# Full rows in the third token tile, norm weights loaded by rows, first weights split in halves

**Profiler page.** How to read it: one execution, slowest core, us unless ns; L and a number is a source line. 1 busy time by engine, 2 the same in 40 slices (tenths; PEclk the granted TensorE clock), 3 DMA queues, 4 the chain that set the end, 5 groups by cost and what they waited for, 6 DMA issues and landing times.

```text
span 1328.5 us, 18308 instructions
## 1 busy us (share of the span) xinstructions
PE 1258.7 (95%) x6808; PEld 1083.8 (82%) x6808; DVE 1005.9 (76%) x1068; ACT 782.1 (59%) x798; POOL 127.0 (10%) x128
## 2 busy tenths in 40 slices
PE   7999999977989999899999999999999999999996
PEld 5899999966878677788888888887887888888885
DVE  3755556389938532588888888888889889888996
ACT  2533345543533212577777777777777777777773
POOL 4312000234520000110000000000000000000110
PEclk9999999988999989699999999999999999999999
DMA  9799952331340043399999999999999999999981
GB/s 254 239 408 400 358 185 81 125 126 64 128 154 10 33 163 126 148 386 387 387 393 383 356 389 380 357 389 380 365 383 352 391 377 358 386 368 344 398 316 39
DMA packets 179050, 374.20 MB, mean 282 GB/s; under 512 B 9697, under 2 KB 49649, under 8 KB 178990
## 3 DMA queue, kind: packets, MB, share of 16 engines
q1 hardware_dynamic: 165086, 335.89, 69.8%
q0 software_dynamic: 9536, 33.06, 6.4%
q10 hardware_dynamic: 4368, 4.47, 1.0%
HBM read 341.14 MB, written 32.25 MB: 281 GB/s over the span
## 4 chain that ended last, share of the span: by engine, by line
PE 80%; DVE 12%; issue 4%; ACT 3%; DMA 1%; SPq 0%; DVEq 0%; ACTq 0%
PE P L631 76%; DVE rstd L1537 2%; DVE w_lo L1749 2%; ACT w_hi L1305 2%; DVE regE L1544 1%; PE P L1047 1%; DVE xl L1757 1%; DVE regC L1551 1%; PE P L843 1%; DVE ring L1522 1%; DVE QS L1546 1%; PE P L648 1%; DMA regD<-in_state_pool 1%; DVE hTl L1778 0%; PE P L1014 0%
## 5 line engine op out<-in xcount | busy, mean ns | idle before, releaser
L1749 DVE TENSOR_TENSOR w_lo<-ring,w_hi 128x2048 fp32r<-128x2048 f32 x264 | 603.7, 2291 | 88.0 <-ACT w_hi L1305 87.2
L1305 ACT ACTIVATE w_hi<-ring 128x2048 fp32r<-128x2048 f32 x264 | 506.1, 1922 | 186.3 <-PE P L631 180.9
L631 PE MATMUL P<-w_hi,xh 128*128 128x512 f32 (+1 forms) x768 | 291.0, 379 | 4.2 <-DVE xl L1757 2.8
L631 PE MATMUL P<-w_hi,xl 128*128 128x512 f32 (+1 forms) x768 | 286.5, 373 | 0.0
L631 PE MATMUL P<-w_lo,xh 128*128 128x512 f32 (+1 forms) x768 | 286.3, 373 | 0.0
L631 PE MATMUL P<-uh,w_hi 128*128 128x288 f32 x656 | 198.9, 303 | 11.0 <-issue 3.7
L631 PE MATMUL P<-uh,w_lo 128*128 128x288 f32 x656 | 195.1, 297 | 0.0
L631 PE MATMUL P<-ul,w_hi 128*128 128x288 f32 x592 | 176.7, 298 | 0.0
L631 PEld LDWEIGHTS P<-w_hi,xh 128*128 128x128 f32 x768 | 145.5, 189 | 29.0 <-issue 2.9
L631 PEld LDWEIGHTS P<-w_hi,xl 128*128 128x128 f32 x768 | 145.3, 189 | 25.7
L631 PEld LDWEIGHTS P<-w_lo,xh 128*128 128x128 f32 x768 | 145.6, 190 | 23.7
(11 more groups left out here) (304 smaller groups left out, 1369.7 us busy)
## 6 DMA issues: line engine op xcount, KB each, us to landing
ring<-in_w_moe_gu SPq DMA_DIRECT2D x176, 1024.0 KB, 7.2
ring<-in_w_moe_down SPq DMA_DIRECT2D x88, 1024.0 KB, 6.8
ring<-in_w_ffn_gu SPq DMA_DIRECT2D x22, 1024.0 KB, 16.5
x_rows<-QS POOLq DMA_DIRECT2D x23, 512.0 KB, 12.0
ring<-in_w_ffn_down SPq DMA_DIRECT2D x4, 2816.0 KB, 11.2
y_rows<-QS POOLq DMA_DIRECT2D x19, 512.0 KB, 21.2
ring<-in_w_kvf SPq DMA_DIRECT2D x4, 2048.0 KB, 8.1
ring<-in_w_q SPq DMA_DIRECT2D x2, 2048.0 KB, 8.9
```

The lines of the kernel that those rows point to most:

```text
L631: return pe.matmul(out, lhsT, rhs, start=start, stop=stop, **kw)
L1305: act.activation(w_hi[:, n % AHEAD, :], piece(n), ACT.Copy).then_inc(S("a_hi"), 1)
L1749: dve.tensor_tensor(w_lo[:, n % AHEAD, :], piece(n), w_hi[:, n % AHEAD, :].bitcast(F32), ALU.subtract)\
```

**Starting point.**

| what | value |
|---|---|
| profiled execution, device time | 1330.21 us |
| its span in the profile | 1328.5 us |
| TensorE busy | 1258.7 us, 95% |
| VectorE, ScalarE busy | 1005.9 us (76%), 782.1 us (59%) |
| chain of waits: TensorE, VectorE, issue, ScalarE | 80%, 12%, 4%, 3% |
| granted TensorE clock, mean | 0.975 |
| the same, 35 to 40, 40 to 45, 45 to 50 us | 1.00, 0.75, 0.91 |
| VectorE scales the band matrices | 14.17 to 15.04 us |

**Task.**

```python
def rms_norm(x, g):
    return x * rsqrt(mean(x * x, -1) + EPS) * g

def pool_mixer(u, hist, ...):            # windows 2, 4, 8, 16; 15 rows of history for the samples
    pooled = windowed means of concat(hist, u)
    diff = pooled - u
    return einsum('bngc,gce->bnge', diff, w_pool) * pool_scale

h = x + pool_mixer(rms_norm(x, g_pool_norm), hist, ...)        # layer 0
h = h + swiglu(rms_norm(h, g_ffn_norm[0]), w_ffn_gu, w_ffn_down)
# shared K and V, forgetting attention, output projection      # layer 1
h = h + moe_swiglu(rms_norm(h, g_ffn_norm[1]), w_router, w_gu, w_down)   # top 2 of 8 experts
```

**Change tried.** The third tile's unused rows are zeroed at the start (VectorE, ahead of the load of the history, which waits for it), and the products and transposes of the first stage and of the hand-off take all 128 rows of it. The routing masks are multiplied by `valid`. The six norm weights are loaded as rows of 128 on ScalarE's queue, transposed in one TensorE instruction and copied; the transposes of the tokens wait for that. The broadcast rows of `g_pool_norm` are loaded on GpSimd's queue instead of ScalarE's. The first block of the dense layer's weights is split in two halves, earlier among the rows. VectorE's chained steps now share one semaphore; that is left out here.

```diff
-        g_pool = sb("g_pool", [128, KC]); p_scale = ...; g_kv = ...; g_attn = ...; g_ffn = ...
+        gains = sb("gains", [128, 6 * KC])
+        g_pool, p_scale, g_kv, g_attn = (gains[:, KC * i:KC * i + KC] for i in range(4))
+        g_ffn = gains[:, 4 * KC:6 * KC].rearrange("p (l c) -> p l c", l=2)
...
+        gain_rows = regC[:, 2 * D:2 * D + 128]
...
@@ SyncE
             sp.dma_start(xtok[0:NS, 2, :], ins["x_sample"][0]).then_inc(S("x_in2"), 16)
+            sp.wait_ge(S("xtok_zero"), 1)
             sp.dma_start(xtok[NS:NS + HIST, 2, :], ins["state_pool"][0, 0]).then_inc(S("x_in2"), 16)
@@ GpSimd
-            for dst, src in ((g_kv, ins["g_kv_norm"]), (g_attn, ins["g_attn_norm"][0]), (g_ffn[:, 1], ins["g_ffn_norm"][1])):
-                    pool.dma_start(dst[:, :], src.rearrange("(c p) -> p c", p=128)).then_inc(S("gains_in"), 16)
+            for rows in (slice(0, NS), slice(96, 128)):
+                pool.dma_start(g_row[rows, :], ins["g_pool_norm"][0:1].to_broadcast([NS, D])).then_inc(S("g_row"), 16)
@@ TensorE, first stage
-            for t in range(3):
-                pe.wait_ge(S(f"x_in{t}"), 32 if t == 2 else 16)
-            for c in range(KC):
-                for t in range(3):
-                    r = 128 if t < 2 else NS
-                    m = pe.transpose(P[c][:, 128 * t:128 * t + r], xtok[0:r, t, 128 * c:128 * c + 128], ident[0:r, 0:r])
-                m.then_inc(S("xT_mm"), 1)
+            pe.wait_ge(S("gain_rows"), 96)
+            pe.transpose(P[7][:, 0:6 * KC], gain_rows[0:6 * KC, :], ident[0:6 * KC, 0:6 * KC]).then_inc(S("gains_mm"), 1)
+            for t in range(2):
+                pe.wait_ge(S(f"x_in{t}"), 16)
+            for c in range(KC):
+                if c == KC - 1:
+                    pe.wait_ge(S("gains"), 1)
+                for t in range(2):
+                    m = pe.transpose(P[c][:, 128 * t:128 * t + 128], xtok[:, t, 128 * c:128 * c + 128], ident[:, :])
+            pe.wait_ge(S("x_in2"), 32)
+            for c in range(KC):
+                pe.transpose(P[c][:, 256:384], xtok[:, 2, 128 * c:128 * c + 128], ident[:, :]).then_inc(S("xT_mm"), 1)
...
-                mm(bank[:, NP:NP + NS + HIST], x[0:NS + HIST, 2, :], from2[0:NS + HIST, g, 0:NS + HIST], False, True,
+                mm(bank[:, NP:NP + NS + HIST], x[:, 2, :], from2[:, g, 0:NS + HIST], False, True,
...
                 for half in range(2):
+                    if f == 0:
+                        pe.wait_ge(S("first_lo"), half + 1)
@@ TensorE, hand-off
-                    mm(P[4][:, 0:3 * NE], ones[0:64, :], headones[0:64, 64:64 + 3 * NE], True, False, skip_group_check=True)
+                    mm(P[4][:, 0:3 * NE], ones[:, :], causal[:, 0:1].to_broadcast([128, 3 * NE]), True, False, ...)
...
-            mm(P[7][:, 2 * NE:3 * NE], before[0:NS, :], masks[0:NS, 2 * NE:3 * NE], False, False, skip_group_check=True)
+            mm(P[7][:, 2 * NE:3 * NE], before[:, :], masks[:, 2 * NE:3 * NE], False, False, skip_group_check=True)
...
-                        r = 128 if t < 2 else NS
-                        m = mm(P[4 + half][:, CAP * j:CAP * j + CAP], htok[0:r, t, 128 * c:128 * c + 128],
-                               pick0[0:r, t, :], t == 0, t == 2)
+                        m = mm(P[4 + half][:, CAP * j:CAP * j + CAP], htok[:, t, 128 * c:128 * c + 128],
+                               pick0[:, t, :], t == 0, t == 2)
...
-                m = pe.transpose(P[2][:, 128 * t:128 * t + r], pick7[0:r, t, :], ident[0:r, 0:r])
+                m = pe.transpose(P[2][:, 128 * t:128 * t + 128], pick7[:, t, :], ident[:, :])
@@ ScalarE
-            for dst, src in ((g_pool, ...), (p_scale, ...), (g_ffn[:, 0], ...)):
-                    act.dma_start(dst[:, :], src.rearrange("(c p) -> p c", p=128)).then_inc(S("first_gains"), 16)
-            for rows in (slice(0, NS), slice(96, 128)):
-                act.dma_start(g_row[rows, :], ins["g_pool_norm"][0:1].to_broadcast([NS, D])).then_inc(S("g_row"), 16)
+            for i, src in enumerate((ins["g_pool_norm"][0], ins["pool_scale"][0], ins["g_kv_norm"], ins["g_attn_norm"][0],
+                                     ins["g_ffn_norm"][0], ins["g_ffn_norm"][1])):
+                act.dma_start(gain_rows[KC * i:KC * i + KC, :], src.rearrange("(c p) -> c p", p=128)).then_inc(S("gain_rows"), 16)
...
             for c in range(KC):
-                if c == 4:
-                    ffn_high(0)
+                if c == 3:
+                    arrived(act, U_GU)
+                if c in (3, 5):
+                    cols = slice(1024 * (c // 5), 1024 * (c // 5) + 1024)
+                    act.activation(w_hi[:, 0, cols].rearrange("p (k n) -> p k n", k=KC), first_raw(cols), ACT.Copy).then_inc(S("first_hi"), 1)
@@ VectorE
+            for rows in (slice(32, 64), slice(64, 128)):
+                m = dve.memset(xtok[rows, 2, :], 0.0)
+            m.then_inc(S("xtok_zero"), 1)
...
+            dve.wait_ge(S("gains_mm"), 1)
+            dve.tensor_copy(gains[:, :], P[7][:, 0:6 * KC]).then_inc(S("gains"), 1)
...
-                               (from2[0:NS + HIST, :, :], band2[0:NS + HIST, :, :], rs_tok[0:NS + HIST, 2:3])):
+                               (from2[:, :, :], band2[:, :, :], rs_tok[:, 2:3])):
...
+            def first_low(half):
+                cols = slice(1024 * half, 1024 * half + 1024)
+                part = lambda a: a[:, 0, cols].rearrange("p (k n) -> p k n", k=KC)
+                dve.wait_ge(S("first_hi"), half + 1)
+                m = dve.tensor_tensor(part(w_lo), first_raw(cols), part(w_hi).bitcast(F32), ALU.subtract)
+                m.then_inc(S("first_lo"), 1)
...
-                if c == 5:
-                    ffn_low(0)
+                if c in (4, 6):
+                    first_low(c // 6)
...
-            dve.tensor_tensor(key[:, :, :], m1[:, :, :], m2[:, :, :], ALU.add).then_inc(S("routed"), 1)
+            then(dve.tensor_tensor(key[:, :, :], m1[:, :, :], m2[:, :, :], ALU.add))
+            dve.tensor_tensor(key[:, :, :], key[:, :, :], bc(valid[:, :]), ALU.mult).then_inc(S("routed"), 1)
```

More of the change, by code:

```diff
@@ L265, in ffn_raw, with first_raw @@
             return w[:, :, 128 * (f % 2):128 * (f % 2) + 128]
+        def first_raw(cols):
+            h = KC * (cols.start // 1024)
+            return ffn_raw(0)[:, h:h + KC, :]
         def ffn_part(part, f):
@@ L501, in _ @@
             assert made == CONSTS
-            for dst, src in ((g_kv, ins["g_kv_norm"]), (g_attn, ins["g_attn_norm"][0]), (g_ffn[:, 1], ins["g_ffn_norm"][1])):
-                with nc.allow_non_contiguous_dma(reason="a gain for each feature, 4 KB"):
-                    pool.dma_start(dst[:, :], src.rearrange("(c p) -> p c", p=128)).then_inc(S("gains_in"), 16)
+            for rows in (slice(0, NS), slice(96, 128)):
+                pool.dma_start(g_row[rows, :], ins["g_pool_norm"][0:1].to_broadcast([NS, D])).then_inc(S("g_row"), 16)
             for half in range(2):
@@ L937, in logits @@
                     pe.wait_ge(S("wrg_ready"), 1)
-                    mm(P[4][:, 0:3 * NE], ones[0:64, :], headones[0:64, 64:64 + 3 * NE], True, False, skip_group_check=True)
+                    mm(P[4][:, 0:3 * NE], ones[:, :], causal[:, 0:1].to_broadcast([128, 3 * NE]), True, False,
+                       skip_group_check=True)
                 for t in range(3):
@@ L985, in _ @@
             for s in range(3):
-                r = 128 if s < 2 else NS
-                m = mm(P[0][:, 0:NE], ones[0:r, :], masks[0:r, NE * s:NE * s + NE], s == 0, s == 2)
+                m = mm(P[0][:, 0:NE], ones[:, :], masks[:, NE * s:NE * s + NE], s == 0, s == 2)
             m.then_inc(S("rank_mm"), 1)
@@ L1391, in _, with then @@
         def _(dve):
[L1392 to L1398, removed]
+            steps = 0
+            def then(ins):
+                nonlocal steps
+                steps += 1
+                ins.then_inc(S("dve_step"), 1)
+                dve.wait_ge(S("dve_step"), steps)
             dve.memset(rs_tok[:, :], 1.0).then_inc(S("x_rstd"), 1)
+            for rows in (slice(32, 64), slice(64, 128)):
+                m = dve.memset(xtok[rows, 2, :], 0.0)
+            m.then_inc(S("xtok_zero"), 1)
             dve.memset(band2[:, :, :], 0.0)
             dve.wait_ge(S("const"), EARLY)
-            then(dve.reciprocal(inv_cnt[:, :], counts[:, :]), "dve_setup")
+            then(dve.reciprocal(inv_cnt[:, :], counts[:, :]))
             old = slice(NS, NS + HIST)
@@ L1406, in _ @@
                 m = dve.tensor_scalar(band2[old, i, old], apart[old, old], float(w - HIST), 1.0 / w, ALU.is_lt, ALU.mult)
-            then(m, "dve_setup")
+            then(m)
             for i in range(4):
                 m = dve.scalar_tensor_tensor(band[:, i, :], apart, 0.0, band[:, i, :], ALU.is_ge, ALU.mult)
-            then(m, "dve_setup")
-            then(dve.tensor_copy(first[:, :, :], band[:, :, 0:16]), "dve_setup")
+            then(m)
+            then(dve.tensor_copy(first[:, :, :], band[:, :, 0:16]))
```

(89 more changed lines are left out.)

31 lines of the change are left out of this document (13 added, 18 removed).

**Predicted.** TensorE was taken as the bound, busy 95% of the span. Terms 4.2 + 3.2 + 1.5 + 3.0 = 11.9 us; 10.7 was kept, giving 1320 us, range 1315 to 1326.

**After the run.** The changed kernel takes 1313.61 us, the median of four runs (1311.64 to 1314.90); the kernel before took 1330.23 us in the four runs beside it.

The account below looks back on a forecast made before the run.

Parts of the forecast that it names:

- which stages gain: First 50 us and the hand-off to the experts: TensorE runs worse there, so what is saved should reach the end.
- 3.7 us for the gathering products: Hand-off: full rows turn 0.94 us into 0.47, eight times over, about 3.7 us of the 4.2 us forecast there.
- 3.2 us for the bands: First stage: 34 band passes take 10.24 us; at the full pace of 0.23 the 48 passes save 3.2 us.
- The start of the bands: First stage: VectorE's zeroing, gain copy, feature copies and scaled bands end near 14.5 us, where the bands started at 16.01 us.
- the prediction's term of 1.5 us: First stage: 1.5 us come back from the bands' earlier start, with shorter transposes and slow loads off ScalarE's queue.
- The idle stretch that was feared ahead of the bands: Before the bands: a new idle stretch may lower the clock, so 10.7 us was kept of the 11.9 us sum.
- the first weights in halves: Dense layer's first block: removes a 2.28 us idle wait and about 1.5 us of low clock; 3.0 us after VectorE's share.

**Why the prediction was right in direction and too small.**

**Right: which stages gain, and that the gain reaches the end.** The prediction said that TensorE bounds the kernel and that the first stage and the hand-off would shorten it. The changed kernel's trace shows 12.5 us gained by the end of the dense layer's first block (9.1 to 10.3 us in the traces of the four kernels that were edited in the hand-off alone) and 7.5 us in the hand-off, and 17.9 us of these 20.0 arrive at the end of the span.

**Wrong: what the few-row products cost.** The prediction read the pace of the full weight loads between the few-row ones, 0.23 us each, as the full pace, and counted only the pauses and the excess above it: 3.7 us for the gathering products and 3.2 us for the bands. That pace was TensorE's lower level. In the changed kernel the gathering passes take 0.213 us each at first, at a granted clock of 0.50, and about 0.11 us once it is 1.00. Few-row products between full ones did two things: each change of shape cost a pause of about 0.22 us, and the clock stayed at its lower level for the whole stage. This is the main cause of the measured outcome. With the few rows put back in the hand-off alone the 48 gathering passes went from 8.05 back to 15.06 us, all at 0.50, and the kernel from 1313.6 to 1321.0 us; with them put back in the bands alone the bands went from 7.2 back to 13.9 us and the kernel to 1321.8 us. The two terms together were forecast at 6.9 us and measured at 7.0 + 7.2 = 14.2 us. In other traces with the same full-row bands these took up to 8.7 us, since the clock rose later, so the band term is 5.6 to 7.2 us.

**How the 7.0 us split.** At the lower level 48 full passes of 0.213 us would take 10.2 us. By this estimate 4.8 us went to the changes of shape (15.06 less 10.2: the pauses, and loads that no longer overlap ahead of them), and 2.2 us to the clock, which rises inside the changed kernel's stage (10.2 less 8.05). Of the 3.3 us that the forecast of 3.7 lacks, 2.2 are the clock and the rest is the pace, 0.213 instead of 0.23 us.

**What is shown of the cause, and what stays open.** A pass with 32 rows is not slower by itself. With 32 rows kept, but all those products put last, so that one change of shape was left where there were sixteen, the 48 passes took 8.28 us, against 7.97 us in the same order with 128 rows. "TensorEngine Tiling (Array Packing)" in the Trainium skill, section "Key Properties", says that changing the tiling mode drains TensorE; its section "Available Configurations" lists tiles of 32 and of 128 rows as different configurations. The pauses of 0.22 us at each change in the trace of the kernel before agree, if a plain product with 32 rows counts as such a mode. Why the clock stayed low is not settled. With the few-row products last, the clock had risen before the first of them ran. With them grouped by halves, it rose 8.7 instead of 5.1 us after the stage's start, after two changes of shape and eight passes with 32 rows. That the changes hold it down, or the few rows, or both, fits these runs.

**Why it was missed.** For the hand-off the windows of before would have shown it: 0.50 from 528 us on. For the first stage they misled: they print 1.00 from the start, but the trace of before has no clock event before some 32 us. The durations tell: 324 ns a full load then, 190 ns at 33 to 39 us. "TensorE: Matmul & The Clock Gate" in the Trainium skill, section "What's actually happening", gives 1.2 GHz as the state of an idle TensorE, the default. This trace agrees, as those full loads took 324 ns.

**The start of the bands: right by luck.** The forecast was near 14.5 us instead of 16.01, set by VectorE's chain of zeroing, copies and scaled bands. In the changed kernel's trace it came at 14.44 us, with TensorE waiting 2.25 us for VectorE's last band. In the six other traces with the same start it came at 15.49 to 16.71 us, 0.7 us later than before to 0.5 us earlier. That VectorE sets it is right in all of them. What moved is the first transpose, that of the norm weights. The changed kernel's trace stands first, that of the kernel with the 32-row products last behind it:

```profile
7.37 0.31 PE L651 MATMUL P<-ident,regC 48*128 48x48 f32 x1 [7.37 <-POOL headones L506]
```

```profile
8.18 0.31 PE L651 MATMUL P<-ident,regC 48*128 48x48 f32 x1 [8.18 <-DMA regC<-in_g_ffn_norm]
15.49 8.91 PE L638 MATMUL P<-regE,regD 128*128 128x143 f32 x48 [2.56 <-DVE regE L1463]
```

In the six traces TensorE waited for the gain loads up to 8.17 to 8.68 us. From the first transpose to the first band it took 7.1 to 8.2 us in all seven, against 6.85 us before: that path got longer, and only its earlier start pays. So the prediction's term of 1.5 us is not confirmed. The idle stretch that was feared ahead of the bands did lower the clock: in the changed kernel's trace it was 0.50 from 16 to 18 us, and the first half of the bands' time ran at that. It is inside the 7.2 us.

**Right: the first weights in halves.** They were forecast at 3.0 us. With the first weights in one piece again, the stretch from the first product with `w_pool` to the end of the first block took 18.28 us instead of 15.50: 2.8 us. The kernel before needed 19.25 us there; most of the other 0.9 us is that its products with `w_pool` took 8.95 instead of 8.01 us, as the clock was still low behind the bands. TensorE still waits 0.70 us for VectorE inside the block, but the clock stays at 1.00 there.

**Not foreseen: one execution gives some of it back.** Between the first block and the gathering products the changed kernel's trace takes 1.4 us more, although the work there is the same but for the routing. In the dense layer's down projection TensorE idles for about 2 us in both kernels. Behind it the clock stays at 1.00 before (192 to 200 us, 62 products in 8 us), while in the changed kernel's trace it falls (0.57 from 178 to 182 us, 20 products in 4 us). It fell there in one other trace, that of the kernel whose few-row products were grouped by halves (485.1 us for the stretch), and not in the other five (482.2 to 483.0 us, 482.99 before). So these runs do not show it as a cost of the change. Why one execution falls and another not was not isolated; it moved the span by about 1.7 us (3.4 us at half the pace), which is also the order of the spread between runs of one kernel. In the changed kernel's trace the early bands and this loss partly cancel.

**What to carry to other kernels.**

On TensorE a product with few rows between full ones was dearer here than a full product. Fill the missing rows with zeros, or put all few-row products together: with one change of shape instead of sixteen, 48 passes took 8.3 instead of 15.1 us. Before a pace is taken as full pace, look at the duration of one known instruction, here a 128x128 weight load of 190 or 330 ns, and not at the printed clock alone. A wait of TensorE can be worth more than its length, since the clock may fall behind it: the halved first weights saved 2.8 us where the wait itself shrank by 1.6 us (2.27 to 0.70). Read a forecast of where a stage starts against several traces before calling it right: here one of seven agreed.

**What the runs showed of the hardware.**

- A change between 128 and 32 (or 47) rows cost TensorE's weight loads a pause of 0.22 to 0.23 us at a granted clock of 0.50, in both directions, and about 0.1 us at 1.00, in the one change of the kernel with the 32-row products last.
- TensorE was busy by its products' records for 15.00 of 15.00 us in the stage with sixteen changes of shape, and the clock still stayed at 0.50; the weight loads were busy for 11.42 us of them. In the changed kernel they were busy for 7.98 of 8 us, and the clock rose.
- A pass with 32 rows takes what a pass with 128 takes: in the kernel with one change of shape, about 0.11 us from load to load at a granted clock of 1.00 for both. At 0.50, in the kernel grouped by halves, eight loads with 32 rows took 1.78 us and sixteen full ones 3.49 us.
- With the same work ahead of it, the clock was low for 3.4 us at the bands in some executions (14.6 to 18.1 us in the changed kernel's) and for 6.8 us in others (15.3 to 22.1 us with the 32-row products last).
